# Ten down projections of a feed-forward block as seven block products each, spread between the gate and up products

### What is the reference?

```python
D_MODEL, SEQ = 1024, 1024
D_FF = 2816                      # 11 groups of 256 columns
...
h = h + mix
f = rmsnorm(h, ln_ffn[i])
h = h + (jax.nn.silu(f @ w_ffn_gate[i]) * (f @ w_ffn_up[i])) @ w_ffn_down[i]
e = rmsnorm(h, ln_ple[i])
h = h + jax.nn.sigmoid(e @ w_ple_gate[i]) * (p[i].astype(h.dtype) @ w_ple_proj[i])
return rmsnorm(h, ln_final)
```

### What does the change do?

The down projection of each of the ten loop rounds becomes seven block products of 4 x 3 matmuls instead of 16 units of 6; the last group's stays as it was. The round is now a list of 21 steps: one down product follows every two gate or up products. Four of the seven operands on the activation side are sums of blocks of the gated product, made on DVE; the weight sums of the down matrix are made on POOL (four more), and every step has its own weight entry (21 instead of 18 a round). The three operands that a later product needs anew are cast and subtracted again. The up projection is no longer put together and scaled in a tile of its own; it is multiplied with the gate out of running banks. Weights are loaded as quarters (256 KB), and the ring has seven places. The gate and up products come in another order.

```diff
-RING = 6
+OPEN_RING = 6
+LOOP_RING = (2, 3, 4, 5, 0, 1, 6)
+RING = len(LOOP_RING)
 EPS = 1e-6
 LEVELS = (64, 32, 16, 8, 4, 2, 1)
 NEAR = len(LEVELS) - 1
 GROUPS = FF // BW
+LOOP = [("gate", 0), ("gate", 1), ("down", 0), ("gate", 2), ("gate", 3), ("down", 1), ("gate", 4), ("gate", 5), ("down", 2),
+        ("gate", 6), ("up", 0), ("down", 3), ("up", 1), ("up", 2), ("down", 4), ("up", 3), ("up", 4), ("down", 5), ("up", 5),
+        ("up", 6), ("down", 6)]
+STEPS = len(LOOP)
+STEP = {key: e for e, key in enumerate(LOOP)}
...
+            for d in range(GROUPS - 1):
+                def used(kind, n):
+                    sp.wait_ge(ent_lo, D_FIRST + STEPS * d + STEP[kind, n] + 1)
+
+                last = d == GROUPS - 2
+                used("gate", 3)
+                a21_load(w_ffn_up, d + 1)
+                used("gate", 4)
+                a11_load(w_ffn_up, d + 1)
+                used("gate", 5)
+                a12_load(w_ffn_up, d + 1)
+                used("down", 2)
+                down_load(d, 1, 0, w12, w12_landed)
+                used("gate", 6)
+                a22_load(w_ffn_up, d + 1)
+                used("down", 3)
+                down_load(d + 1, 1, 1, w22, w22_landed)
+                used("up", 3)
+                down_load(d + 1, 0, 0, w11, w11_landed)
+                if not last:
+                    a21_load(w_ffn_gate, d + 2)
+                    used("up", 4)
+                    a11_load(w_ffn_gate, d + 2)
+                used("down", 5)
+                down_load(d + 1, 0, 1, w21, w21_landed)
+                if not last:
+                    used("up", 5)
+                    a12_load(w_ffn_gate, d + 2)
+                    used("up", 6)
+                    a22_load(w_ffn_gate, d + 2)
+                else:
+                    used("down", 6)
+                    down_load(d + 1, 1, 0, w12, w12_landed)
...
+            def matrix_s1_s2_s4(sums8, pieces):
+                pool.wait_ge(a21_landed, pieces)
+                pool.wait_ge(a22_landed, pieces)
+                nc.gpsimd.tensor_tensor(a21[:], a21[:], a22[:], ALU.add).then_inc(sum_done, 1)
+                pool.wait_ge(sum_done, sums8 + 1)
+                nc.gpsimd.tensor_tensor(a11[:], a21[:], a11[:], ALU.subtract).then_inc(sum_done, 1)
+                pool.wait_ge(sum_done, sums8 + 2)
+                nc.gpsimd.tensor_tensor(a12[:], a12[:], a11[:], ALU.subtract).then_inc(sum_done, 1)
+
+            def matrix_s3(d, kind):
+                pool.wait_ge(ent_lo, d * STEPS + (D_FIRST + STEP[kind, 2] + 1))
+                nc.gpsimd.tensor_tensor(a11[:], a22[:], a11[:], ALU.subtract).then_inc(sum_done, 1)
+
+            def down_s1(d):
+                pool.wait_ge(w21_landed, d * 16 + 16)
+                pool.wait_ge(w22_landed, d * 16 + 16)
+                nc.gpsimd.tensor_tensor(w21[:], w21[:], w22[:], ALU.add).then_inc(down_sum, 1)
+
+            def down_s2(d):
+                pool.wait_ge(down_sum, d * 4 + 1)
+                nc.gpsimd.tensor_tensor(w11[:], w21[:], w11[:], ALU.subtract).then_inc(down_sum, 1)
+
+            def down_s3(d):
+                pool.wait_ge(down_sum, d * 4 + 2)
+                nc.gpsimd.tensor_tensor(w12[:], w22[:], w11[:], ALU.subtract).then_inc(down_sum, 1)
+
+            def down_s4(d):
+                pool.wait_ge(ent_lo, d * STEPS + (D_FIRST + STEP["down", 4] + 1))
+                nc.gpsimd.tensor_tensor(w12[:], w12[:], w11[:], ALU.subtract).then_inc(down_sum, 1)
+
             with pool.Fori(0, GROUPS - 1) as d:
-                matrix_lo(d * 18, D_FIRST, d * 8 + 8, d * 32 + 16)
-                for j in range(2):
-                    entry_lo(d * 18, D_FIRST + 7 + j, down_piece(j))
-                matrix_lo(d * 18, D_FIRST + 9, d * 8 + 12, d * 32 + 32)
-                for j in range(2):
-                    entry_lo(d * 18, D_FIRST + 16 + j, down_piece(j))
+                def step_lo(*steps):
+                    for e in steps:
+                        kind, n = LOOP[e]
+                        entry_lo(d * STEPS, D_FIRST + e, DOWN_SOURCE[n] if kind == "down" else MATRIX_SOURCE[n])
+
+                step_lo(0, 1)
+                matrix_s1_s2_s4(d * 8 + 8, d * 32 + 32)
+                step_lo(2)
+                down_s1(d)
+                step_lo(3)
+                matrix_s3(d, "gate")
+                down_s2(d)
+                step_lo(4, 5)
+                down_s3(d)
+                step_lo(6, 7, 8, 9, 10, 11, 12)
+                matrix_s1_s2_s4(d * 8 + 12, d * 32 + 48)
+                step_lo(13)
+                matrix_s3(d, "up")
+                step_lo(14)
+                down_s4(d)
+                step_lo(*range(15, STEPS))
             for j in range(4):
-                entry_lo(0, END + j, down_piece(j))
+                entry_lo(0, END + j, end_piece(j))
...
+                for k in range(STEPS):
+                    e = k + 6
+                    if e < STEPS:
+                        loop_hi(e, d * 8 + 8, d * 4, d * 32 + 32, d * 16 + 16, freed(k - 1))
                     elif not last:
-                        matrix_hi(D_FIRST + q, q - 18, d * 8 + 16, d * 32 + 48, *released(q - 6))
-                    elif q < 22:
-                        entry_hi(D_FIRST + q, down_piece(q - 18), (d_landed, d * 32 + (48 if q < 20 else 64)), *released(q - 6))
-
-                for k in range(18):
-                    step_hi(k + 5)
+                        loop_hi(e - STEPS, d * 8 + 16, d * 4 + 4, d * 32 + 64, d * 16 + 32, freed(k - 1))
+                    elif e - STEPS < 4:
+                        half = ((w11_landed, w12_landed), (w21_landed, w22_landed))[(e - STEPS) // 2]
+                        entry_hi(END + e - STEPS, end_piece(e - STEPS), (half[0], 16 * GROUPS), (half[1], 16 * GROUPS), freed(k - 1))
                     if k == 0:
-                        gu_high(d * 2, 0, gu_hi)
-                    if k < 7:
-                        product_copy(k, d * 14 + 14, d * 8 + 8, 0)
-                        if k == 1:
-                            gu_high(d * 2, 1, gu_hi)
-                    elif k < 9:
-                        gate_act(d * 2 + 2, k - 7)
-                    elif k < 16:
-                        product_copy(k - 9, d * 14 + 21, d * 8 + 12, 1)
+                        cast_high(d2_hi[:], d2_raw[:], (b_sum, d * 4 + 3))
+                        cast_high(d3_hi[:], d3_raw[:], (b_sum, d * 4 + 1))
+                        cast_high(d4_hi[:], d4_raw[:], (b_sum, d * 4 + 4))
+                    if k == STEP["gate", 6] + 1:
+                        act.wait_ge(c_done, d * C_STEP + (C_OPEN + 4))
+                        nc.scalar.activation(gate_c[:, 1, :], gate_c[:, 1, :], ACT.Silu).then_inc(gate_silu, 1)
+                    kind, n = LOOP[k]
+                    if kind == "gate":
+                        matrix_copy(n, d * 14 + 14, d * 6 + 8, d * C_STEP + C_OPEN, d * 4 + 2, 0)
+                    elif kind == "up":
+                        matrix_copy(n, d * 14 + 21, d * 6 + 11, d * C_STEP + C_OPEN, d * 4 + 2, 1)
+                    if k == STEP["down", 0]:
+                        cast_high(d1_hi[:], gate_c[:, 0, both(1)], (b_sum, d * 4 + 2), (aux.filled, d * 28 + (F_DOWN + 4)))
+                    if k == STEP["down", 1]:
+                        cast_high(d2_hi[:], gate_c[:, 1, both(1)], (aux.filled, d * 28 + (F_DOWN + 8)))
+                    if k == STEP["down", 2]:
+                        gate_act(d + 2, 0)
+                        cast_high(d3_hi[:], gate_c[:, 1, both(0)], (aux.filled, d * 28 + (F_DOWN + 12)))
+                    if k == STEP["down", 5]:
+                        if last:
+                            cast_high(end_hi[:, 0, both(0)], gate_c[:, 0, both(0)], (gu_ready, N_GU - 3))
+                        else:
+                            cast_high(d1_hi[:], gate_c[:, 0, both(0)], (gu_ready, d * 4 + 3), (aux.filled, d * 28 + (F_DOWN + 24)))
+                    if last and k == STEP["up", 5]:
+                        cast_high(end_hi[:, 1, both(1)], gate_c[:, 1, both(1)], (gu_ready, N_GU - 2))
+                    if last and k == STEP["up", 6]:
+                        cast_high(end_hi[:, 0, both(1)], gate_c[:, 0, both(1)], (gu_ready, N_GU - 1))
+                        cast_high(end_hi[:, 1, both(0)], gate_c[:, 1, both(0)], (gu_ready, N_GU))
...
+            def down_add(d, j):
+                half, c = [(0, 0), (0, 1), (1, 1), (1, 0), (0, 0), (1, 1), (0, 1)][j]
+                for i in range(4):
+                    n, m = 4 * j + i, 4 * half + i
+                    dve.wait_ge(aux.filled, d * 28 + (F_DOWN + n + 1))
+                    V.tensor_tensor(h[:, m, both(c)], h[:, m, both(c)], aux.bank(F_DOWN + n)[:], ALU.add).then_inc(aux.drained, 1)
+
+            def b_sums_early():
+                V.tensor_tensor(d3_raw[:], gate_c[:, 1, both(1)], gate_c[:, 0, both(1)], ALU.subtract).then_inc(b_sum, 1)
```

(166 more changed lines are left out.)

277 lines of the change are left out of this document (132 added, 145 removed).

### Where does the old version spend its time?

One profiled execution on the slowest core, in us unless ns is written; L12 is line 12 of the kernel. 1 busy time (PEld: TensorE's weight loads), 2 busy tenths in 40 slices (PEclk: granted clock), 3 DMA queues, 4 the chain that ended last, 5 costly groups with the idle time before them and its releaser, 6 DMA issues.

```text
span 1150.4 us, 15254 instructions
## 1 busy us (share of the span) xinstructions
PE 1134.8 (99%) x5688; PEld 945.0 (82%) x5688; DVE 650.8 (57%) x767; ACT 409.3 (36%) x651; POOL 568.1 (49%) x368
## 2 busy tenths in 40 slices
PE   9999999999999999999999999999999999999997
PEld 6788999787888788888888888888888888877887
DVE  7565586639548964445454444454535454795335
ACT  7411112154324632323232333333332333464325
POOL 0011275205128686666566656565656566582203
PEclk9999999999999999999999999999999999999999
DMA  7211111113200111111111111111111110501004
GB/s 250 91 37 38 38 38 38 37 66 123 88 10 10 55 56 55 55 55 55 55 55 55 55 55 55 55 55 55 55 55 54 46 46 18 194 8 46 10 1 147
DMA packets 26150, 67.96 MB, mean 59 GB/s; under 512 B 2496, under 2 KB 7680, under 8 KB 24192
## 3 DMA queue, kind: packets, MB, share of 16 engines
q1 hardware_dynamic: 26112, 67.44, 16.8%
HBM read 63.24 MB, written 4.19 MB: 59 GB/s over the span
## 4 chain that ended last, share of the span: by engine, by line
PE 89%; DVE 5%; POOL 2%; issue 2%; ACT 1%; DMA 1%; SPq 0%; POOLq 0%; DVEq 0%; ACTq 0%
PE pb L1678 16%; PE pb L1679 16%; PE pb L1680 16%; PE pb L1902 11%; PE pb L1903 11%; PE pb L1904 11%; POOL sums L667 2%; PE pb L1806 2%; DVE t_raw L1433 1%; DVE t_lo L1446 1%; PE pb L1790 1%; PE pb L1767 1%; PE pb L1752 1%; DMA w_raw<-in_w_in_dram 1%; PE pb L1787 1%
## 5 line engine op out<-in xcount | busy, mean ns | idle before, releaser
L1499 DVE TENSOR_TENSOR h<-h,pb 128x512 f32<-128x512 f32 x176 | 116.5, 682 | 52.2 <-PE pb L1680 51.0
L517 POOL TENSOR_TENSOR w_lo<-w_raw,w_hi 128x2048 fp32r<-128x2048 f32 x10 | 49.4, 4940 | 186.8 <-ACT w_hi L695 140.9
L1902 PE MATMUL pb<-t_hi,r_hi 128*128 128x512 f32 x352 | 137.7, 391 | 0.7 <-DVE t_lo L1446 0.7
L1904 PE MATMUL pb<-t_hi,r_lo 128*128 128x512 f32 x352 | 137.0, 389 | 0.0
L1903 PE MATMUL pb<-t_lo,r_hi 128*128 128x512 f32 x352 | 136.9, 389 | 0.0
L583 POOL TENSOR_TENSOR r_lo<-raw_b,r_hi 128x512 fp32r<-128x512 f32 x63 | 90.5, 1437 | 91.3 <-ACT r_hi L831 91.3
L583 POOL TENSOR_TENSOR r_lo<-raw_a,r_hi 128x512 fp32r<-128x512 f32 x63 | 85.1, 1351 | 85.0 <-ACT r_hi L831 84.9
L1678 PE MATMUL pb<-gu_hi,r_hi 128*128 128x512 f32 x320 | 124.5, 389 | 0.0
L1679 PE MATMUL pb<-gu_lo,r_hi 128*128 128x512 f32 x320 | 124.5, 389 | 0.0
L1680 PE MATMUL pb<-gu_hi,r_lo 128*128 128x512 f32 x320 | 124.5, 389 | 0.0
L831 ACT CAST r_hi<-raw_b 128x512 fp32r<-128x512 f32 x63 | 39.2, 621 | 193.8 <-POOL raw_b L601 137.5
(11 more groups left out here) (241 smaller groups left out, 2621.5 us busy)
## 6 DMA issues: line engine op xcount, KB each, us to landing
raw_d<-in_w_ffn_down_dram SPq DMA_DIRECT2D x22, 512.0 KB, 3.5
w_raw<-in_w_in_dram SPq DMA_DIRECT2D x7, 1024.0 KB, 5.0
raw_a<-in_w_ffn_gate_dram SPq DMA_DIRECT2D x11, 512.0 KB, 3.3
raw_b<-in_w_ffn_gate_dram SPq DMA_DIRECT2D x11, 512.0 KB, 4.5
raw_a<-in_w_ffn_up_dram SPq DMA_DIRECT2D x10, 512.0 KB, 3.5
raw_b<-in_w_ffn_up_dram SPq DMA_DIRECT2D x10, 512.0 KB, 4.4
h<-in_x_t_dram SPq DMA_DIRECT2D x16, 256.0 KB, 7.1
w_raw<-in_w_out_dram SPq DMA_DIRECT2D x4, 1024.0 KB, 4.8
```

The costliest lines, as they stand in the source:

```text
L517: nc.gpsimd.tensor_tensor(w_lo[s][:, 0:size], w_raw[s][:, 0:size], w_hi[s][:, 0:size].bitcast(F32), ALU.subtract).then_inc(w_lo_ready[s], 1)
L1499: V.tensor_tensor(h[:, m, both(c)], h[:, m, both(c)], aux.bank(F_DOWN + n)[:], ALU.add).then_inc(aux.drained, 1)
L1902: M(bank[:], wh[:, k, :], x_h[:, k, :], start=start and k == 0, stop=False, skip_group_check=True)
L1904: i = M(bank[:], wl[:, k, :], x_h[:, k, :], start=False, stop=k == HK - 1, skip_group_check=True)
```

### How long did it take before?

| What | Value |
|---|---|
| time, median of 3 runs (lowest, highest) | 1152.79 us (1152.45, 1154.56) |
| span of the profiled execution | 1150.4 us |
| PE busy | 1134.8 us (99%), 5688 matmuls |
| DVE busy | 650.8 us (57%) |
| POOL busy | 568.1 us (49%) |
| ACT busy | 409.3 us (36%) |
| DMA, mean over the span | 59 GB/s |
| chain that ended last | PE 89%, DVE 5%, POOL 2%, issue 2% |
| down matmuls inside the loop | 3 x 320, mean 389 ns each |
| h<-h,pb additions on DVE | 176, mean 682 ns |

### What was predicted before the run?

The prediction took PE to bound the loop and summed 1152.8 - 27 (rounds) + 3 (first round) + 5 (late load) + 1 (last gated operand) to about 1134 us, between 1126 and 1145 us 8 times in 10.

### Did it help?

Run time went down by 0.92%.

| What | Before | After |
|---|---|---|
| median time (lowest, highest), 4 runs each | 1152.62 us (1151.98, 1154.56) | 1142.08 us (1141.46, 1143.15) |
| ratio of the times, 95% interval | | 0.9908 (0.9893 to 0.9922) |
| span of the profiled execution | 1150.4 us | 1141.3 us |
| matmuls on PE | 5688 | 5568 |

The change makes the kernel 10.5 us faster, 0.9%. The loop has 120 matmuls less, worth 27.2 us by the pace of the earlier trace rows, so 17 us of them did not arrive.

A forecast was written before the change was run, and what follows sets the result against it.

The forecast's parts named there:

- The saving in the rounds: Loop rounds, bound by PE: 252 instead of 264 matmuls at 0.226 us each, 2.7 us less a round, 27 us in ten.
- POOL would be busy 49 of 57 us a round and hold nothing up: Loop rounds: POOL's 33 operations take 43 us, plus 4 us of stretching beside DVE and 2 us of hand-overs; no steady wait.
- DVE was put at 40 us: Loop rounds: 12 more additions into h and small operations on DVE, an estimated 40 us a round.
- The way to a slower kernel: Loop rounds: POOL's operations average over 1.9 us, rounds take about 62 us, the kernel about 1180 us; slower given 0.08.
- The wait at the first round: First loop round: first down product after two products instead of seven, operand behind some 8 us of DVE work; about 3 us once.
- The end of the loop, the late load: Behind the loop: last stage's gate weights load later, then cast and subtraction delay POOL's run of sums; 5 us.
- The wait for the last gated operand: At the loop's end: a wait for the last gated operand, adding 1 us.

### Why was the prediction right in its direction and its range, and too hopeful by 8 us?

The main cause of the measured outcome: 120 matmuls less in a loop that PE alone bounds give 27.2 us, and one wait of 11.7 us ahead of the first down product of the loop, with 1.9 us of half clock behind it, takes half of that back. With 12 more matmuls left out of each round the kernel took 1116.5 us instead of 1142.1, another 25.6 us; with the wait cut from 11.7 to 2.9 us (first operand first in DVE's order, most of six operations of POOL beside it left out) it took 1134.1 us.

- **The saving in the rounds, 2.7 us each, 27 us in all: right.** The loop's stretch keeps its pace of 0.226 us a matmul with PE busy for all of it, and leaving out 12 more matmuls a round gained 25.6 us of the 27.2 that they are worth.
- **POOL would be busy 49 of 57 us a round and hold nothing up: right.** It is busy 88%, 50 us of a round. DVE was put at 40 us and is busy 80%, 46 us; that did not matter. The way to a slower kernel, POOL pacing the rounds, had room to spare: with the 12 more matmuls left out PE had no gap even in rounds of 54.4 us with POOL at 93%.
- **The wait at the first round, put at 3 us: this step failed. It was 11.7 us, and 13.6 us with the clock.** The place was right (the first down product now comes after two products, 5.4 us, instead of seven, and its operand stands behind DVE's work), the size was not. DVE's work there was taken as some 8 us; with POOL nearly silent the same chain took 10.3 us, and in the kernel itself 16.1 us. The prediction had counted the stretching of POOL beside DVE, and had not put the same stretching on DVE's side, where it fell on the path: subtractions and products of two tiles in SBUF took 2.2 instead of 1.2 us for 1024 columns and 1.7 instead of 0.7 us for 512. The trace of the kernel before had it at the same place already (2.20 us for the product of the first row). With POOL's six operations there cut to 16 columns the wait fell by 6.9 us, to 4.8, and the time by 5.6 us, to 1136.5.
- **Why so much work stood there.** The operand's place is the other share. With its cast and subtraction moved ahead of the second row and the sums, the first wait fell to 2.6 us, but 4.0 us came up at the second down product, whose banks DVE had not emptied; the time fell by 4.3 us, to 1137.8. The order alone is thus not the cure: the change both added work to DVE there (four sums of blocks, 5.7 us with their stretching) and took away the slack in front of it. In the kernel before, the low parts were ready at 412.2 us, which the new order would have found late as well (it asks for them at about 404.5 us); PE asked for them only behind seven gate products of 2.7 us that begin at about 399 us, at 418.1.
- **The clock: not in the sum.** The granted clock fell from 1.00 to 0.50, from 2.4 to 1.2 GHz, while PE stood still, and came back 4 us after the work: 1.9 us. The Trainium skill, in "TensorE: Matmul & The Clock Gate", Part 1, tells of the same two levels, and the trace agrees.
- **The end of the loop, the late load, put at 5 us: right in its mechanism, mis-sized, 2.9 us.** The first gate weights of the last stage are loaded once the last product is done, which is now later against the loop's end, and a cast, a subtraction and a run of sums on POOL follow. The load, issued four products earlier, brought the stage behind the loop from 154.3 back to 151.5 us in the trace of that edit. Alone its time (1141.2 us) did not stand clear of the spread; added to the two edits of the opening it came with 3.6 us less, of which the traces show 2.2 behind the loop. The late load did hold the cast back by 4.9 us (from 5.6 to 0.7 us ahead of the first addition of the last down projection). But the subtraction behind it came only 3.2 us later, as it had started 1.9 us after the end of its cast in the kernel before, and the sums start 2.5 and end 2.9 us later.
- **The wait for the last gated operand, put at 1 us: 1.2 us, near by luck.** What released PE was an addition into h that empties a bank. In DVE's order it stands behind the low parts of the gated operands.
- **The sum, and the range.** The terms add up to 1134.8 us, not 1134. The wait and the clock cost 10.6 us more than the 3 us put for them, the two terms of the end 1.9 us less than the 6 put for them. That the time stayed in the range up to 1145 us owes something to luck: the miss in one step was nearly as large as the distance from the forecast to that bound.

The account by the two traces: of 27.2 us, 11.7 are lost in the wait, 1.9 to the clock, 1.2 at the loop's end and 2.9 behind it, 17.7 in all. That leaves 9.5; the spans differ by 9.1 and the medians by 10.5. In the shortest run with all three edits, 1130.5 us (a time to learn from and not a kernel to use, as most of six operations of POOL is left out in it), a wait of 2.9 us at the second down product was left. POOL was let go just as DVE made three low parts (5.2 us instead of 1.9), and the additions that empty the banks stand behind them. Whether a POOL silent until after those would have cleared it was not tried.

### What carries over to other kernels?

When an interleaved schedule takes the place of one in blocks, read the first round and the stage behind the loop apart from the steady one: the block order was slack for them, and the new order asks for its first operand sooner. Count a chain on DVE with the durations it has beside a busy POOL if both read two tiles from SBUF, and put what the next product needs at its head, operands and the emptying of banks alike. A saving that PE alone bounds is best checked by leaving the same number of matmuls out again.

### What did the runs show of the hardware?

- **DVE and POOL slow each other, both ways, by the kind of operation.** In the kernel after, DVE's operations with both inputs in SBUF take 2.2 us (1024 columns) or 1.7 us (512) beside POOL and 1.2 or 0.7 us alone; POOL's take 2.24 instead of 1.29 us. DVE's additions with one input in PSUM keep their 0.68 us whatever POOL does (mean of 280 additions into h). The Trainium skill, in "SBUF — State Buffer", section "SBUF: two separate sides", says that the two engines share a pair of ports, taken by one of them for a whole instruction, in the case of a DVE operation only where it has two SBUF inputs or works in a mode of two ports. By that rule the additions from PSUM should not be touched, and the trace agrees.
- **Blocked time counts as busy.** DVE showed no gap between 404.4 and 416.3 us, busy 11.73 of 11.90 us, while five of the operations in it took 4.9 us longer than the same ones with POOL nearly silent. In the steady rounds DVE's 80% and POOL's 88% hold a share of it too (POOL's low parts of gate and up weights take 1.67 us in the mean there, 1.29 alone), and PE still had no gap.
- **The half clock came behind a wait of only 2.9 us.** In the run with both edits of the opening PE stood still from 411.9 to 414.8 us; the granted clock was 1.00 through that and 0.57 from 416 to 420 us, when PE was busy again, which cost 1.7 us, so the price of a wait can come after it.
